# Reordering VectorE's and GpSimd's steps in a software-pipelined attention

**Trace summary.** One profiled execution on the slowest core, in us unless ns is written; L12 is line 12 of the kernel. 1 busy time (PEld: TensorE's weight loads), 2 busy tenths in 40 slices (PEclk: granted clock), 3 DMA queues, 4 the chain that ended last, 5 costly groups with the idle time before them and its releaser, 6 DMA issues.

```text
span 3859.8 us, 33012 instructions
## 1 busy us (share of the span) xinstructions
PE 3606.9 (93%) x12600; PEld 1743.5 (45%) x12600; DVE 1170.6 (30%) x2612; ACT 763.9 (20%) x1772; POOL 426.9 (11%) x393
## 2 busy tenths in 40 slices
PE   7999999999999898788887889999999999999999
PEld 3555555445444433233332334555444455554444
DVE  3356556444101303101111034543221145432211
ACT  2134553223201200000000022322110122221100
POOL 0003333111000000000000002101220021012200
PEclk9899999999999899999999999999999999999999
DMA  8413223112114599999999971112212211122120
GB/s 285 157 62 90 72 89 110 52 49 96 66 66 181 192 409 409 409 409 409 409 409 409 409 300 55 39 39 87 87 66 82 82 55 39 39 93 87 66 82 28
DMA packets 302209, 634.08 MB, mean 164 GB/s; under 512 B 32554, under 2 KB 145818, under 8 KB 301798
## 3 DMA queue, kind: packets, MB, share of 16 engines
q1 hardware_dynamic: 241278, 592.28, 41.0%
q10 hardware_dynamic: 60776, 39.70, 3.8%
HBM read 625.50 MB, written 10.24 MB: 165 GB/s over the span
## 4 chain that ended last, share of the span: by engine, by line
PE 74%; DMA 19%; DVE 3%; SPq 1%; ACT 1%; issue 1%; POOL 0%; ACTq 0%; DVEq 0%; POOLq 0%
PE psum L308 32%; PE psum L1638 9%; DMA arena<-in_w_exp_gate_dram 7%; DMA arena<-in_w_exp_up_dram 7%; PE psum L810 6%; PE psum L2441 4%; PE psum L2898 4%; PE psum L2934 4%; DMA arena<-in_w_exp_down_dram 4%; PE psum L1462 2%; PE psum L1490 2%; PE psum L1471 2%; PE psum L2919 1%; SPq L277 1%; PE psum L2336 1%; DMA arena<-in_w_ada_dram 1%
## 5 line engine op out<-in xcount | busy, mean ns | idle before, releaser
L308 PE MATMUL psum<-arena 128*128 128x512 f32 (+1 forms) x3200 | 1299.1, 564 | 2.6 <-POOL arena L2040 2.4
L308 PEld LDWEIGHTS psum<-arena 128*128 128x128 f32 x3200 | 606.7, 192 | 674.8 <-issue 653.7
L2441 PE MATMUL psum<-arena 128*64 128x512 f32 x3072 | 692.3, 596 | 143.5 <-DMA arena<-in_w_exp_up_dram 74.3
L2441 PEld LDWEIGHTS psum<-arena 128*64 128x64 f32 x3072 | 231.7, 136 | 585.3 <-issue 567.1
L1638 PE MATMUL psum<-arena 128*128 128x512 f32 x768 | 341.2, 598 | 0.0
L810 PE MATMUL psum<-arena 128*128 128x512 f32 (+1 forms) x768 | 256.6, 492 | 1.1 <-DVE arena L550 1.1
L1638 PEld LDWEIGHTS psum<-arena 128*128 128x128 f32 x768 | 143.2, 190 | 184.4 <-issue 183.5
L2977 POOL TENSOR_SCALAR arena<-arena 128x512 f32<-128x512 f32 x88 | 138.3, 1572 | 683.4 <-ACT arena L2956 683.4
L2983 DVE SCALAR_TENSOR_TENSOR arena<-arena 128x512 f32<-128x512 f32 x88 | 66.3, 753 | 426.4 <-POOL arena L2977 426.4
L810 PEld LDWEIGHTS psum<-arena 128*128 128x128 f32 x768 | 144.8, 191 | 108.1 <-issue 96.5
L1510 ACT ACTIVATE arena<-arena 128x512 f32<-128x512 f32 (+3 forms) x224 | 134.3, 600 | 176.9 <-DVE arena L1570 176.8
(11 more groups left out here) (276 smaller groups left out, 2929.6 us busy)
## 6 DMA issues: line engine op xcount, KB each, us to landing
arena<-in_w_exp_gate_dram SPq DMA_DIRECT2D x128, 1024.0 KB, 18.7
arena<-in_w_exp_up_dram SPq DMA_DIRECT2D x128, 1024.0 KB, 18.6
arena<-in_w_exp_down_dram SPq DMA_DIRECT2D x128, 1024.0 KB, 18.6
arena<-in_w_in_dram SPq DMA_DIRECT2D x64, 1024.0 KB, 5.3
arena<-in_w_up_dram SPq DMA_DIRECT2D x88, 512.0 KB, 4.9
arena<-in_w_ada_dram SPq DMA_DIRECT2D x24, 1024.0 KB, 9.3
arena<-in_w_down_dram SPq DMA_DIRECT2D x20, 1024.0 KB, 5.1
arena<-acs_scratch ACTq DMA_DIRECT2D x64, 256.0 KB, 4.7
```

Source lines behind the costliest of these rows:

```text
L308: mm = pe.matmul(shaped(b, l, r), l, r, start=kt == 0, stop=kt == nkt - 1)
L2441: mm = pe.matmul(banks[n][64 * j:64 * j + 64, :], lhs[:, kt, 64 * j:64 * j + 64], w, start=kt == 0, stop=kt == 2 * nkb - 1)
```

**Starting point.**

| | us |
|---|---|
| median of 3 runs (lowest to highest) | 3861.64 (3860.15 to 3862.76) |
| the profiled execution: its own time | 3861.64 |
| the profiled execution: span in the trace | 3859.8 |
| TensorE busy | 3606.9 (93%) |
| VectorE busy | 1170.6 (30%) |
| ScalarE busy | 763.9 (20%) |
| GpSimd busy | 426.9 (11%) |

**Reference program.**

```python
# first block, 16 heads of 64: local keys under a mask with a bias, and 256 context keys
s_loc = einsum('bqhd,bkhd->bhqk', q_r, k_r) * scale + bias
s_ctx = einsum('bqhd,bkhd->bhqk', q_r, k_ctx) * scale
p = softmax(concatenate([where(mask, s_loc, -inf), s_ctx], -1), -1)
out = einsum('bhqk,bkhd->bqhd', p, v)
# second block, per layer: differential attention (two score maps of 32 channels per head) ...
p = softmax(where(causal, sc, NEG_INF), axis=-1)
a = p[:, :, 0] - lam * p[:, :, 1]
o = rms_norm(einsum('bhqk,bhkd->bhqd', a, vf), g_head) * (1.0 - lam_init)
# ... and heads with one map each, under a causal or a dilated mask
p = softmax(sc, axis=-1); o = einsum('bhqk,bhkd->bhqd', p, v)
```

**Patch.** In VectorE's step, the reciprocals of the sums move from the same step as the scores of their unit to the next step, where they come first; the scores come second; the weighting of the unit before, which came first, comes third. GpSimd's scaling of the second map moves to the next step, too.

```diff
-            yield from att2_steps(J, (1, weights), (2, turned), (0, scores), (0, sums), (3, outs), (4, heads))
+            yield from att2_steps(J, (1, sums), (0, scores), (1, weights), (2, turned), (3, outs), (4, heads))
@@ def pool_att_2
-            yield from att2_steps(J, (0, lambda i, u: J.pool_tables(pool, i)), (0, second))
+            yield from att2_steps(J, (0, lambda i, u: J.pool_tables(pool, i)), (1, second))
```

**Estimate beforehand.** TensorE was taken to set the pace in both attention stages. 48 us of new waits less 19.8 us of old gave +28 us, +25 us where waits coincide: 3887 us, 8 in 10 between 3861 and 3912.

**After the run.** Slower: a run takes 1.4% more time than it did.

The changed kernel takes 3913.4 us (median; 3908.0 to 3921.2) against 3861.5 us before: a ratio of 1.0136, 95% interval 1.0118 to 1.0153, so 52 us slower where 25 us were forecast.

The account below looks back on a forecast made before the run.

Parts of the forecast that it names:

- the mechanism and the places: Both attention stages: weighting of unit i-2 follows unit i-1's score evictions, so TensorE waits at 28 zero-filler steps.
- 48 us of new waits: Zero-filler steps, 4 in the first attention and 12 in each later one: 28 at estimated mean 1.7 us.
- 19.8 us of old waits: TensorE's transposes of the weights (L1471), whole program: 15.1 us of it for L1577; all taken as removed.
- filler covers the new dependency: Where projection work stands between scores and transposes, it hides the dependency; one row of 16 matmuls is 3.73 us.
- the wait for the exponential: VectorE's idle time before L1557, waiting for ScalarE: off the path, and taken out of VectorE's order by the change.
- a wait was priced by its length alone: TensorE's zero-filler waits: 1.8 us, with L1577 2.1 us, about 1.0 us for units of 128 columns.
- GpSimd's scaling was taken to run beside the evictions: GpSimd's scaling of the second map: takes 1.56 us, but now runs beside VectorE's score evictions.
- The correction for waits that coincide: Sum of new and old TensorE waits: a little less where waits coincide, +25 us instead of +28 us.
- The rival that the forecast priced at 3855 us: Causal attention's first head pairs: VectorE runs ahead, stalls below 0.5 us; 3861.6 + 14 - 20; no separate chance given.

**Why the direction was right and the size was half of it.**

**The main cause.** VectorE's weighting of a unit now stands behind the eviction of the next unit's scores, and TensorE makes those scores just before it needs the weighted unit for its transposes. Where no projection work stands between, the wait is exposed. This happens at 26 steps per execution, with 1.2 to 2.8 us each; at one of them the wait is for VectorE's copies of the transposes, which stand behind the scores too. When the old order was given back only to the units concerned, and the new order kept for all others, the kernel took 3854.5 us, 0.17% less than before the change. So the loss of 52 us hangs on these places alone.

**What the forecast had right.** It named the mechanism and the places. Its sum was 48 us of new waits, less the 19.8 us of old waits ahead of the transposes: +28 us. With only VectorE's weighting put behind the scores, which is the mechanism that it priced, the transposes wait 49.5 us in all, 29.7 us more than before. That the two agree so well is in part luck. The 48 us were 28 waits at an estimated mean of 1.7 us; measured there were 26, at 1.85 us (48.0 us, without two waits of 0.77 us behind filler). The two missing steps are the second step of each layer of the second block, where there is no unit to transpose yet. And the old waits did not simply go: the six longest stood at the same kind of step, and new ones stand in their place. That filler covers the new dependency held: where filler stands ahead, no wait exceeds 0.76 us. And the wait for the exponential was off the path, as said: VectorE's idle time before the reciprocals in the second block's first layer fell from 27.6 to 1.8 us, and the kernel became slower all the same.

**The step that failed: a wait was priced by its length alone.** The sum had no term for TensorE's clock. With 18 of the 26 waits the granted clock fell to 0.50, 1.2 of 2.4 GHz, and the 16 matmuls behind one wait took 8.84 us instead of 7.15 us: a wait of 2.36 us cost another 1.69 us. The length of the wait alone does not decide it: after waits of 2.12 and 2.13 us at the same place of the second block's two layers, the same 16 matmuls took 3.73 us at a clock of 1.00 and 5.41 us after a fall. So the extra time of the matmuls goes with the clock, and not with the wait as such. Summed as time x (1 - granted clock), the three stages lose 32.5 us to the clock after the change and 18.8 us before. Some of that time falls into the waits, where a slow clock costs nothing; over TensorE's busy time alone, in stretches of 1 us, the loss is 32.2 us after and 15.7 us before, 16.5 us more. An experiment bears the price out: with two matmuls on constants put into the waits (one in the later head pairs), which keep TensorE busy and leave the delay on the path as it is, the clock stayed at 1.00 and the kernel took 3882.4 us instead of 3913.4 us. These 31 us (28 us by the ratios) are to be set against the whole 32 us, as the loss that was there before the change went too. The page "TensorE: Matmul & The Clock Gate" of the Trainium skill, section "HAM oscillation — how this bites in real kernels", describes such a loop, in which TensorE starts again at half clock after each wait, there for DMA and for longer waits; this trace agrees on the level, 0.50, but has it with only 18 of the 26 waits for VectorE.

**A smaller step that failed: GpSimd's scaling was taken to run beside the evictions.** It does so only where GpSimd is free. At the first steps of the differential attention (the heads with two score maps) its queue holds a rotary multiply of 1.27 us ahead of the scaling, and the multiply itself waits for ScalarE. At one such step the scaling's input was ready at 2373.06 us, but the multiply began at 2375.70 us and the scaling at 2376.95 us; VectorE waited 1.06 us for it. The whole change makes the transposes wait 56.3 us, 6.8 us more than with only the weighting put behind the scores, and 6.1 of these are for the joining of two maps (L1577), which needs the scaled one; the forecast had put this term at nothing. With the reciprocals and the scaling one step later, but the weighting left ahead of the scores, the kernel lost 0.31% (0.18 to 0.45%); with only the weighting put behind the scores it lost 1.09% (0.94 to 1.24%). So the weighting behind the scores is the main part, and moving the scaling adds the rest.

**The correction for waits that coincide was about right.** The forecast took 3 us off its sum for it, +25 us instead of +28 us. In the first block one older wait of 2.3 us, of the scores for VectorE's copies at L1602, did go as the new waits came.

**What the sum comes to now.** The waits ahead of the transposes grew by 36.5 us; less those 2.3 us, TensorE's idle time in the three stages grew by 34.2 us, against the 25 us of the forecast. The slower clock adds 16.5 us. Of the 52.6 us by which the stages grew, 1.9 us of busy time are left, with no cause shown.

The rival that the forecast priced at 3855 us, in which VectorE runs ahead and the stalls shrink below 0.5 us, did not come: VectorE did get ahead, and at one of the 26 steps it stood waiting 2.69 us for scores, but it can't evict them before TensorE has made them, and TensorE makes them directly ahead of the transposes.

**What to carry to other kernels.**

In a software pipeline, look for the steps at which the engine that sets the pace has nothing else to do, and count there what the helper engine does between the last input and the result needed next; removing a wait on the helper is worth nothing if its result comes later at those steps. Price a wait of TensorE by its length and by the half-clock stretch that may follow it: here the clock cost 16.5 us on top of 34.2 us of waiting. When a part moves to another step, read every queue it stands in at its new place, GpSimd's too, and what the operations ahead of it wait for.

**What the runs showed that was not expected.**

Waits of 1.2 to 2.8 us on TensorE came with a granted clock of 0.50 for some microseconds in 18 of 26 cases, in stages in which it was busy for over 90% of the time. No run here shows what decides whether a wait is followed by such a fall: of two waits of 1.15 us at the same place of the two layers, one was and one was not. Useless matmuls of 1.98 us in the place of a wait of 2.36 us took the clock loss of the stages from 32.5 us to nothing and made the whole kernel 31 us faster; twice as many, which hold the transposes up for 3.54 us, still left it some 10 us faster than idling.

The kernel before the change loses 15.7 us of busy time to the clock, too. Whether matmuls put into its waits would win that back was not tried.
